# Up product of a SwiGLU FFN: stationary weights for nine of eleven chunks, high and low tokens side by side, and one preparation hook

## The chip, the cores and the metric

The kernel runs on one core of a Trainium2 chip. The metric is the device time of the core in microseconds (us), the median of several executions. Engines in the profile: PE is TensorE's matmul, PEld its weight load, DVE is VectorE, ACT ScalarE, POOL GpSimd, SP the engine whose queue issues the weight transfers.

## The reference

256 tokens of 1024 features pass two layers. Each layer is a SwiGLU FFN, a mixer, and a second FFN, each with a residual and a layer norm. What matters here:

```python
def swiglu_ffn(x, w_up, w_down):
    gate, up = jnp.split(x @ w_up, 2, axis=-1)       # (1024, 2 * 2816)
    return (jax.nn.silu(gate) * up) @ w_down         # (2816, 1024)

# in each of two layers
x = layer_norm(ALPHA * x + 0.5 * swiglu_ffn(x, ffn1_w_up[l], ffn1_w_down[l]), ...)
x = layer_norm(ALPHA * x + hybrid_mixer(x, ...), ...)
x = layer_norm(ALPHA * x + 0.5 * swiglu_ffn(x, ffn2_w_up[l], ffn2_w_down[l]), ...)

# in the mixer's state-space branch, per group of channels
a_bar = jnp.exp(lam * dt)
b_bar = ((a_bar - 1.0) / lam)[:, :, None] * lax.complex(b_re, b_im)
```

## The kernel before

**Numbers.** Every factor of a large product is split into a high and a low part (fp32r). A product is high x high, high x low and low x high, all added in PSUM. Weights come from HBM in slots of 128 x 1024 fp32 (two transfers of 256 KB) into `raw` (4 slots); ScalarE copies the high part into `whi` (`split_hi`, line 430), VectorE subtracts for the low part into `wlo` (`split_lo`, line 1246). The ring of split slots holds 8, which is two chunks of the up product; a slot is free when TensorE counts `pe_used`. The tokens' parts are `xh` and `xl`, feature-major: `xh[:, k, token]`.

**Up product.** The 2816 gate and 2816 up features are cut into 11 chunks of 256 + 256 (4 weight slots each). The tokens are stationary: for each of two token tiles `t` and each of 8 `k` tiles, three matmuls of 512 columns (256 gate, 256 up) go to bank `2 * b + t` (`up_pass`, lines 744 to 746 inside `split_mm`), `b` being the chunk's parity. ScalarE takes silu of the gate half (line 453), VectorE multiplies by the up half into `h` (line 1274), tokens on the partitions. TensorE then transposes `h` (`h_transpose`, line 768, four transposes of 128 x 128), a chunk late, into bank `4 + b`; ScalarE copies the high part `hh` (line 444), VectorE subtracts for `hl` (line 1264). Chunks 0 to 2 are written out, 3 to 10 run in a loop of 4 passes with two chunks each. In ScalarE's and VectorE's chunk the four splits for two chunks ahead stand behind the first token tile's operation and ahead of the second's. The opening of the first FFN loads and splits as it goes; the other FFNs begin with `first_chunks`, where the chunks 0 and 1 take turns by token tile.

**Down product.** 22 weight slots; per slot `k`, 12 matmuls of 512 columns with `hh`, `hl` stationary, into the banks `ACC[t]` and the next. The last 8 slots are finished for token tile 0 first (`late_pass`), so that its norm runs beside the rest. The norm is on VectorE, its reciprocal root (`rstd`, line 1671) on GpSimd, and the normalized tokens are transposed for the next stage into the banks `XT`.

**Preparation of the state-space matrices.** GpSimd works in order. In the first FFN of layer 0 (for layer 0) and in the second FFN of layer 0 (for layer 1) it runs `prepare`: in the first, the table of attention biases (`gather_bias`, line 1681, 31 operations); then the angles (waiting for VectorE's `clamp`, line 1355), ScalarE's sine (line 464), coefficients, powers of the rotation in `tab_c` and `tab_s` by doubling (operations of up to 128 x 512), and then per quarter of the channels `b_bar` and its rotated form (`prepare_b`) and two rows of `c_t`. After a quarter TensorE transposes the four parts and forms the direct term (`prepare_quarter`, line 923 ff.), at the slots k = 2, 6, 11 of the down product and in `late_pass`; ScalarE copies to `b_t`, VectorE to `k0_t`. `b_bar` holds one quarter, so GpSimd waits for TensorE between quarters. Behind `prepare`, on the same engine, stands the `rstd` of the FFN.

## Time and profile before

| | us |
|---|---|
| median of 3 executions | 1118.52 (1117.92 to 1119.52) |
| profiled execution, its span from the first to the last instruction | 1117.5 |
| TensorE busy in it | 1105.8 |
| VectorE busy | 752.0 |
| ScalarE busy | 561.1 |
| GpSimd busy | 391.1 |
| mean granted TensorE clock | 0.999 |

The profile is of one execution. The span leaves out what lies around the first and the last instruction; of the profiled execution only the span is given, and the median of the others is 1.0 above it. A line number in a row is that of the kernel before; a line can be that of a helper. Matmuls are pipelined: the duration of one is longer than the distance between the starts of two, and it is the starts that tell what a stream of them costs.

### The profile page before, as it was taken

The page shows a single profiled execution, that of the slowest core. Times are in us where ns is not written, and L with a number is a line of the kernel's source. Part 1 is how long each engine was busy: PE and PEld are TensorE (multiplying, and loading weights), DVE is VectorE, ACT ScalarE, POOL GpSimd, SP SyncE. Part 2 cuts the span into 40 slices and gives each one's busy share as a digit, 9 for nine tenths or more (in the row PEclk, how much of TensorE's full clock was granted, in tenths as well). Part 3 has the DMA queues.
Part 4 walks back from the last instruction along what each step waited for, and adds up shares of the span by engine and source line. Part 5 has one row for each costly group of instructions (what it writes and reads, how often), then busy time and mean ns, then how long its engine had stood idle before and what let it go on. Part 6 is the DMA issues. An engine that isn't in the chain of part 4 may idle for free.

```text
span 1117.5 us, 17726 instructions
## 1 busy us (share of the span) xinstructions
PE 1105.8 (99%) x5979; PEld 917.9 (82%) x5979; DVE 752.0 (67%) x1073; ACT 561.1 (50%) x805; POOL 391.1 (35%) x560
## 2 busy tenths in 40 slices
PE   9999999999999999999999999999999999999997
PEld 7788888997788888888888888889877888888886
DVE  6657755789977865675575555467898787565544
ACT  6545433674873554543344544336748645453540
POOL 4889975107700188998500000011275000000001
PEclk9999999999999999999999999999999999999999
DMA  9776753644565577565367575536535666657541
GB/s 287 242 228 208 247 176 113 211 136 137 157 223 192 166 224 242 184 221 187 112 201 227 159 245 192 192 91 226 164 112 160 209 199 210 211 172 241 189 150 38
DMA packets 158655, 208.95 MB, mean 187 GB/s; under 512 B 12760, under 2 KB 107128, under 8 KB 158592
## 3 DMA queue, kind: packets, MB, share of 16 engines
q1 hardware_dynamic: 155232, 202.29, 56.7%
q10 hardware_dynamic: 2592, 3.67, 1.2%
q0 software_dynamic: 768, 2.17, 0.6%
q8 instruction: 37, 0.61, 0.2%
q14 instruction: 26, 0.21, 0.1%
HBM read 207.02 MB, written 1.06 MB: 186 GB/s over the span
## 4 chain that ended last, share of the span: by engine, by line
PE 82%; DVE 8%; ACT 3%; issue 3%; DMA 2%; SPq 1%; POOLq 0%; POOL 0%; DVEq 0%; ACTq 0%
PE ps L744 25%; PE ps L746 25%; PE ps L745 25%; DVE wlo L1246 4%; PE ps L768 2%; DMA raw<-in_ffn_w_up 1%; DVE score L1441 1%; ACT whi L430 1%; DMA raw<-in_w_in 1%; PE ps L758 1%; PE ps L986 1%; DVE gates L1413 1%; PE ps L1123 1%; PE ps L1125 1%; PE ps L1126 1%
## 5 line engine op out<-in xcount | busy, mean ns | idle before, releaser
L1246 DVE TENSOR_TENSOR wlo<-raw,whi 128x1024 fp32r<-128x1024 f32 (+1 forms) x371 | 475.7, 1298 | 188.4 <-ACT whi L430 174.2
L430 ACT CAST whi<-raw 128x1024 fp32r<-128x1024 f32 (+1 forms) x371 | 384.7, 1044 | 287.1 <-PE ps L746 225.2
L744 PE MATMUL ps<-whi,xh 128*128 128x512 f32 x976 | 384.4, 394 | 0.2 <-DVE wlo L1246 0.2
L746 PE MATMUL ps<-whi,xl 128*128 128x512 f32 x976 | 377.8, 387 | 0.0
L745 PE MATMUL ps<-wlo,xh 128*128 128x512 f32 x976 | 377.4, 387 | 0.0
L744 PEld LDWEIGHTS ps<-whi,xh 128*128 128x128 f32 x976 | 183.3, 188 | 39.0 <-issue 3.4
L746 PEld LDWEIGHTS ps<-whi,xl 128*128 128x128 f32 x976 | 183.2, 188 | 37.8
L745 PEld LDWEIGHTS ps<-wlo,xh 128*128 128x128 f32 x976 | 183.5, 188 | 34.9
L1671 POOL TENSOR_TENSOR rstd<-var_eps,cst 128x1 f32<-128x1 f32 x12 | 18.2, 1518 | 529.8 <-DVE var_eps L1295 520.7
L744 PE MATMUL ps<-whi,hh 128*128 128x512 f32 (+1 forms) x355 | 139.5, 393 | 0.0
L746 PE MATMUL ps<-whi,hl 128*128 128x512 f32 (+1 forms) x355 | 137.7, 388 | 0.0
L745 PE MATMUL ps<-wlo,hh 128*128 128x512 f32 (+1 forms) x355 | 137.6, 388 | 0.0
L1274 DVE SCALAR_TENSOR_TENSOR h<-silu,ps 128x256 f32<-128x256 f32 x88 | 36.4, 416 | 97.6 <-ACT silu L453 97.6
L453 ACT ACTIVATE silu<-ps 128x256 f32<-128x256 f32 x88 | 33.0, 379 | 134.9 <-PE ps L746 134.8
L746 PEld LDWEIGHTS ps<-whi,hl 128*128 128x128 f32 x355 | 66.7, 188 | 13.9
L744 PEld LDWEIGHTS ps<-whi,hh 128*128 128x128 f32 x355 | 66.7, 188 | 13.5
L745 PEld LDWEIGHTS ps<-wlo,hh 128*128 128x128 f32 x355 | 66.7, 188 | 13.1
L1840 POOL TENSOR_TENSOR h_st<-tab_c,gates 128x512 f32<-128x512 f32 x8 | 10.3, 1294 | 115.3 <-DVE wlo L1246 88.6
L1647 POOL TENSOR_TENSOR small<-small 128x16 f32<-128x16 f32 x102 | 38.2, 375 | 8.5 <-ACT small L464 0.7
L1123 PE MATMUL ps<-xh,whi 128*128 128x256 f32 x128 | 37.4, 292 | 0.0
L1125 PE MATMUL ps<-xl,whi 128*128 128x256 f32 x128 | 36.2, 283 | 0.0
L1126 PE MATMUL ps<-xh,wlo 128*128 128x256 f32 x128 | 36.1, 282 | 0.0
(195 smaller groups left out, 1209.3 us busy)
## 6 DMA issues: line engine op xcount, KB each, us to landing
raw<-in_ffn_w_up SPq DMA_DIRECT2D x351, 256.0 KB, 4.0
raw<-in_ffn_w_down SPq DMA_DIRECT2D x176, 256.0 KB, 3.1
raw<-in_w_in SPq DMA_DIRECT2D x128, 256.0 KB, 3.4
raw<-in_w_branch SPq DMA_DIRECT2D x32, 256.0 KB, 3.3
raw<-in_w_out SPq DMA_DIRECT2D x32, 256.0 KB, 3.8
bias_g<-bias_rows ACTq DMA_DIRECT2D x16, 192.0 KB, 3.7
raw<-in_w_in SPq DMA_DIRECT2D x16, 148.0 KB, 2.3
affine<-in_ln_g SPq DMA_DIRECT2D x4, 512.0 KB, 5.6
```

What stands on the lines that cost most here:

```text
L430: nc.scalar.copy(whi[:, s % RING, 0:w], raw[:, s % RAW, 0:w]).then_inc(S["hi_done"], 1)
L453: nc.scalar.activation(silu[:, t, :], ps[:, 2 * b + t, 0:CW], ACT.Silu).then_inc(S["silu_done"], 1)
L744: nc.tensor.matmul(o, ah, bh, start=start, stop=False)
L745: nc.tensor.matmul(o, ah, bl, start=False, stop=False)
L746: return nc.tensor.matmul(o, al, bh, start=False, stop=stop)
L768: ins = nc.tensor.transpose(ps[:, 4 + b, k * SEQ + i * P:k * SEQ + (i + 1) * P], h[:, b, i, k * P:(k + 1) * P], ident[:, :])
L1123: nc.tensor.matmul(o, hi, xh[:, k, :], start=k == 0 and m % 2 == 0, stop=False, skip_group_check=True)
L1125: nc.tensor.matmul(o, hi, xl[:, k, :], start=False, stop=False, skip_group_check=True)
L1126: ins = nc.tensor.matmul(o, lo, xh[:, k, :], start=False, stop=k == KT - 1, skip_group_check=True)
L1246: nc.vector.tensor_tensor(wlo[:, s % RING, 0:w], raw[:, s % RAW, 0:w], f32(whi[:, s % RING, 0:w]), ALU.subtract).then_inc(S["split_done"], 1)
L1274: nc.vector.scalar_tensor_tensor(out=h[:, b, t, :], in0=silu[:, t, :], scalar=0.5, in1=ps[:, 2 * b + t, CW:2 * CW], op0=ALU.mult, op1=ALU. ...
L1647: ins = nc.gpsimd.tensor_tensor(o, a, b, f)
```

## The change

Chunks 0 and 1 of each up product stay as they are (`OLD_C`). From chunk 2 on the weights are stationary: for each `k` tile and each of 2 x 2 weight tiles of 128 features, one matmul of 512 columns streams the high and the low tokens, which now lie side by side in `x_hl`, against the high weights, and one of 256 columns streams the high tokens against the low weights, into the first half of the same bank. A chunk fills four banks (`UP_BANKS`). The result has features on the partitions already, so that `h` isn't transposed; the two halves of each bank are added first: ScalarE copies the second halves to `silu` and `h[:, 0]`, VectorE adds them in PSUM, ScalarE takes silu, VectorE multiplies in PSUM, ScalarE copies `hh`, VectorE subtracts for `hl`. The transposes of chunks 0 and 1 move into chunk 2. A feature chunk waits until the chunk two before it is split (`h_split`), and the down product waits for chunk 9.

The banks `ACC`, `XT` and the projection's second pair move. GpSimd's preparation is put in another order: angles, the transfers of B and C, then the table of biases, coefficients, all four quarters of B (in place in `b_raw` for the rotated parts), all of C, and last the tables, with `h[:, 1]` as their scratch and two operations fewer for each of six doublings. `clamp` stands first in VectorE's FFN, `negate_c` behind chunk 2. TensorE's four hooks become `turn_b` at k = 5 and `direct_terms` at k = 9; VectorE waits for `tab_ready` ahead of the first use of the tables in the mixer.

```diff
+OLD_C = 2
+TURN_H = {0: 0, 2: 1}
...
-    xh = sb("xh", [P, KT, SEQ], F32R)
-    xl = sb("xl", [P, KT, SEQ], F32R)
+    x_hl = sb("x_hl", [P, KT, 2, SEQ], F32R)
+    xh, xl = x_hl[:, :, 0, :], x_hl[:, :, 1, :]
...
-    b_bar = place("b_bar", [P, 4, P])
+    b_bar = place("b_bar", [P, NQ, 2, P])
...
-    ACC = [2, 6]
-    XT = [4, 6]
+    ACC = [2, 4]
+    XT = [0, 6]
+    UP_BANKS = [(0, 6), (2, 4)]
...
+    def by_features(f, c):
+
+        return (NC_UP - OLD_C) * f + c - OLD_C
+
+    def halves(b, g):
+
+        banks = slice(UP_BANKS[b][g], UP_BANKS[b][g] + 2)
+        return ps[:, banks, 0:SEQ], ps[:, banks, SEQ:2 * SEQ]
...
+            def token_chunk(f, s, c):
                 for t in range(NT):
-                    wait_up(act, i, f, s, c, t)
...
+                    wait_up(act, f, s, c, t)
+                    if c > 0:
+
+                        act.wait_ge(S["h_ready"], 2 * by_tokens(f, c) + t - 1)
+                    nc.scalar.activation(silu[:, t, :], ps[:, 2 * c + t, 0:CW], ACT.Silu
                                          ).then_inc(S["silu_done"], 1)
-                    if t == 0:
+                    if t == (1 if f == 0 and c == 0 else 0):
                         for q in range(4):
-                            split_hi(i, s + RING + q)
-                if not first:
-                    h_hi(f, c - 1, 1 - b)
+                            split_hi(0, s + RING + q)
+                if c > 0:
+                    h_hi(f, c - 1)
+
+            def feature_chunk(i, f, s, c, b):
+
+                split_hi(i, s + RING)
+                split_hi(i, s + RING + 1)
+                act.wait_ge(S["pe_used"], used(s + 4) + RING * i)
+                nc.scalar.copy(silu[:, :, :], halves(b, 0)[1]).then_inc(S["gate_low"], 1)
+                nc.scalar.copy(h[:, 0, :, :], halves(b, 1)[1]).then_inc(S["up_low"], 1)
+                act.wait_ge(S["gate_sum"], by_features(f, c) + 1)
+                nc.scalar.activation(silu[:, :, :], halves(b, 0)[0], ACT.Silu).then_inc(S["gate_silu"], 1)
+                split_hi(i, s + RING + 2)
+                act.wait_ge(S["up_h"], by_features(f, c) + 1)
+                nc.scalar.copy(hh[:, bass.ds(2 * c, 2), :], halves(b, 1)[0]).then_inc(S["hh_done"], 1)
+                split_hi(i, s + RING + 3)
...
-                nc.scalar.copy(b_t[:, :, q, :], ps[:, 0, :].rearrange("p (v n) -> p v n", v=4)
+                nc.scalar.copy(b_t[:, q, :, :], ps[:, TURNED_B[q], :].rearrange("p (v n) -> p v n", v=4)
...
-                for c in range(PEEL):
-                    up_chunk(0, f, s0 + 4 * c, c, c % 2, first=c == 0)
+                for c in range(OLD_C):
+                    token_chunk(f, s0 + 4 * c, c)
                     if c == 1 and prep is not None:
                         prepare_angles(prep)
+                h_hi(f, OLD_C - 1)
+                for c in range(OLD_C, PEEL):
+                    feature_chunk(0, f, s0 + 4 * c, c, c % 2)
...
                 for k in range(HK - RING):
                     splits(s0 + UP_Q + RING + k, 1)
-                    if k == 5:
-                        h_hi(f, NC_UP - 1, (NC_UP - 1) % 2)
-                    if prep is not None and k in PREP:
-                        prepare_b(prep, PREP[k])
-                if prep is not None:
-                    prepare_b(prep, NQ - 1)
+                    if prep is not None and TURN_B_AT <= k < TURN_B_AT + NQ:
+                        prepare_b(prep, k - TURN_B_AT)
...
+            def feature_chunk(i, f, s, c, b, first=False):
+
+                if first:
+                    pe.wait_ge(S["h_ready"], 2 * by_tokens(f, 0) + NT)
+                else:
+                    pe.wait_ge(S["h_split"], steps(f, c - 2) + 1)
+                for q in range(4):
+                    wait_split(s + q, i)
+                    for kk in range(2):
+                        k = 2 * q + kk
+                        for g in range(2):
+                            for m in range(2):
+                                bank, at = UP_BANKS[b][g] + m, kk * 512 + g * CW + m * P
+                                nc.tensor.matmul(ps[:, bank, :], w(whi, s + q, at, at + P), x_hl[:, k, :, :],
+                                                 start=k == 0, stop=False)
+                                ins = nc.tensor.matmul(ps[:, bank, 0:SEQ], w(wlo, s + q, at, at + P), xh[:, k, :],
+                                                       start=False, stop=k == KT - 1)
+                    ins.then_inc(S["pe_used"], 1)
+                    if first and q in TURN_H:
+                        h_transpose(f, TURN_H[q])
...
-                up_pass(0, 0, 4, 1, 1, 0, False)
-                up_pass(0, 0, 4, 1, 1, 1, False)
-                h_transpose(0, 0, 0, False)
+                up_pass(4, 1, 0)
+                up_pass(4, 1, 1)
...
-                up_pass(0, f, s, 0, 0, 0, False, None, stage)
-                up_pass(0, f, s + 4, 1, 1, 0, False, lambda: x_transpose(stage, 1))
-                up_pass(0, f, s, 0, 0, 1, False, None, stage)
-                up_pass(0, f, s + 4, 1, 1, 1, False)
-                h_transpose(f, 0, 0, False)
+                up_pass(s, 0, 0, None, stage)
+                up_pass(s + 4, 1, 0, lambda: x_transpose(stage, 1))
+                up_pass(s, 0, 1, None, stage)
+                up_pass(s + 4, 1, 1)
...
-                if prep is not None:
-                    prepare_quarter(prep, f, NQ - 1)
...
                 if stage is not None:
+                    if prep is not None:
+                        pe.wait_ge(S["bt_ready"], NQ * (prep + 1))
+                        pe.wait_ge(S["k0_ready"], prep + 1)
                     x_transpose(stage, 0)
...
+            def turn_b(l, f):
+
+                pe.wait_ge(S["bbar_ready"], NQ * (l + 1))
+                pe.wait_ge(S["h_split"], steps(f, NC_UP - 1) + 1)
+                for q in range(NQ):
+                    for v in range(4):
+                        ins = nc.tensor.transpose(ps[:, TURNED_B[q], v * P:v * P + P], bar(q, v), ident[:, :])
+                    ins.then_inc(S["bt_done"], 1)
+
+            def direct_terms(l):
+
+                pe.wait_ge(S["bt_ready"], NQ * (l + 1))
+                pe.wait_ge(S["ct_ready"], l + 1)
+                for q in range(NQ):
+                    for v in range(2):
+                        for r in range(4):
+                            rows = slice(32 * r, 32 * r + 32)
+                            ins = nc.tensor.matmul(ps[rows, 0, 32 * q:32 * q + 32], b_bar[:, q, v, rows],
+                                                   c_t[:, v, 4 * q + r, :], start=v == 0, stop=v == 1)
                 ins.then_inc(S["k0_done"], 1)
 
...
                 s = s0 + UP_Q
+                pe.wait_ge(S["h_split"], steps(f, NC_UP - 2) + 1)
                 for k in range(HK - RING):
-                    if k % 2 == 0:
-                        pe.wait_ge(S["h_split"], steps(f, k // 2) + 1)
                     wait_split(s + k)
                     for t in range(NT):
                         ins = wide_k(s + k, k, t, hh, hl, ACC[t], HK - 1)
                     ins.then_inc(S["pe_used"], 1)
-                    if k == 5:
-                        h_transpose(f, NC_UP - 1, (NC_UP - 1) % 2)
-                    if prep is not None and k in PREP:
-                        prepare_quarter(prep, f, PREP[k])
+                    if prep is not None and k == TURN_B_AT:
+                        turn_b(prep, f)
+                    if prep is not None and k == DIRECT_AT:
+                        direct_terms(prep)
                 late_pass(f, s, HK - RING, HK, hh, hl, following, prep)
...
+            def feature_chunk(i, f, s, c, b):
+
+                split_lo(i, s + RING)
+                split_lo(i, s + RING + 1)
+                dve.wait_ge(S["gate_low"], by_features(f, c) + 1)
+                nc.vector.tensor_tensor(halves(b, 0)[0], halves(b, 0)[0], silu[:, :, :], ALU.add
+                                        ).then_inc(S["gate_sum"], 1)
+                dve.wait_ge(S["up_low"], by_features(f, c) + 1)
+                nc.vector.tensor_tensor(halves(b, 1)[0], halves(b, 1)[0], h[:, 0, :, :], ALU.add
+                                        ).then_inc(S["up_sum"], 1)
+                split_lo(i, s + RING + 2)
+                dve.wait_ge(S["up_sum"], by_features(f, c) + 1)
+                dve.wait_ge(S["gate_silu"], by_features(f, c) + 1)
+                nc.vector.scalar_tensor_tensor(out=halves(b, 1)[0], in0=silu[:, :, :], scalar=0.5, in1=halves(b, 1)[0],
+                                               op0=ALU.mult, op1=ALU.mult).then_inc(S["up_h"], 1)
+                split_lo(i, s + RING + 3)
                 dve.wait_ge(S["hh_done"], steps(f, c) + 1)
                 k = bass.ds(2 * c, 2)
-                nc.vector.tensor_tensor(hl[:, k, :], ps[:, 4 + b, :].rearrange("p (k n) -> p k n", k=2),
-                                        f32(hh[:, k, :]), ALU.subtract).then_inc(S["h_split"], 1)
...
+                nc.vector.tensor_tensor(hl[:, k, :], halves(b, 1)[0], f32(hh[:, k, :]), ALU.subtract
+                                        ).then_inc(S["h_split"], 1)
...
-                for c in range(PEEL):
-                    up_chunk(0, f, s0 + 4 * c, c, c % 2, first=c == 0, early=c < 2)
-                    if c == 0 and prep is not None:
-                        clamp(prep)
+                if prep is not None:
+                    clamp(prep)
+                for c in range(OLD_C):
+                    token_chunk(f, s0 + 4 * c, c)
+                h_lo(f, OLD_C - 1)
+                for c in range(OLD_C, PEEL):
+                    feature_chunk(0, f, s0 + 4 * c, c, c % 2)
+                if prep is not None:
+                    negate_c(prep)
...
                 for k in range(HK - RING):
                     splits(s0 + UP_Q + RING + k, 1)
-                    if k == 5:
-                        h_lo(f, NC_UP - 1, (NC_UP - 1) % 2)
-                    if k == 0 and prep is not None:
-                        negate_c(prep)
-                    if prep is not None and k in PREP:
-                        prepare_k0(prep, PREP[k])
-                if prep is not None:
-                    prepare_k0(prep, NQ - 1)
...
+                    dve.wait_ge(S["tab_ready"], l + 1)
                 if q >= 2:
...
-                if l == 0:
-                    gather_bias()
                 pool.wait_ge(S["par_landed"], 16 * (l + 1))
...
                 op(m(5), m(4), k(12), ALU.add, S["angle_ready"])
+                pool.dma_start(b_raw[:, :, :, :], A["ssm_b_rows"][l]).then_inc(S["b_landed"], 16)
+                pool.dma_start(c_t[:, 0:2, :, :], A["ssm_c_rows"][l]).then_inc(S["c_landed"], 16)
+                if l == 0:
+                    gather_bias()
                 pool.wait_ge(S["sincos_ready"], l + 1)
...
+
+                pool.wait_ge(S["b_landed"], 16 * (l + 1))
+                pool.wait_ge(S["ct_ready"], l + 1)
+                for q in range(NQ):
+                    prepare_b(q)
+                for q in range(NQ):
+                    js = slice(4 * q, 4 * q + 4)
+                    cmul(c_t[:, 2, js, :], c_t[:, 3, js, :], col(11, js), col(12, js), c_t[:, 0, js, :],
+                         c_t[:, 1, js, :], -1, S["ca_ready"])
+                    pool.wait_ge(S["ca_ready"], NQ * l + q + 1)
+
+                pool.wait_ge(S["ht_done"], OLD_C * (l + 1))
+                now, then = (18, 19), (21, 22)
...
-                        pr = m(18)[:, js].unsqueeze(2).to_broadcast([P, step, n])
-                        pi = m(19)[:, js].unsqueeze(2).to_broadcast([P, step, n])
-                        t = b_bar[:, :, :].rearrange("p v n -> p (v n)")[:, 0:step * n].rearrange(
+                        pr = m(now[0])[:, js].unsqueeze(2).to_broadcast([P, step, n])
+                        pi = m(now[1])[:, js].unsqueeze(2).to_broadcast([P, step, n])
+                        t = h[:, 1, :, :].rearrange("p t n -> p (t n)")[:, 0:step * n].rearrange(
...
-                        op(s1, s1, t, ALU.add)
+                        op(s1, s1, t, ALU.add, S["tab_ready"] if 2 * n == HALF and j + step == NJ else None)
                     n *= 2
                     if n < HALF:
-                        square(m(21), m(22), m(18), m(19))
-                        op(m(18), m(21), k(14), ALU.mult)
-                        op(m(19), m(22), k(14), ALU.mult)
...
+                        square(m(then[0]), m(then[1]), m(now[0]), m(now[1]))
+                        now, then = then, now
...
+TURN_B_AT, DIRECT_AT = 5, 9
+TURNED_B = [0, 1, 6, 7]
...
```

## Rows read from the trace of the kernel before

**Rows 1.** The page: busy time of each engine; granted clock in 40 slices

```profile
PE 1105.8 (99%) x5979; PEld 917.9 (82%) x5979; DVE 752.0 (67%) x1073; ACT 561.1 (50%) x805; POOL 391.1 (35%) x560
...
PEclk9999999999999999999999999999999999999999
```

**Rows 2.** Chain that ended last, first FFN: start us, us, what

```profile
41.11 0.44 PE ps L768 x4
...
120.66 0.44 PE ps L768 x4
```

**Rows 3.** TensorE's timeline: start us, us, engine, line, operation; then a weight-load group

```profile
250.82 0.39 PE L745 MATMUL ps<-wlo,xh 128*128 128x512 f32 x1
...
259.88 0.39 PE L746 MATMUL ps<-whi,xl 128*128 128x512 f32 x1
...
240.21 0.28 PE L1126 MATMUL ps<-xh,wlo 128*128 128x256 f32 x1
...
247.16 0.40 PE L744 MATMUL ps<-whi,xh 128*128 128x512 f32 x1
...
212.21 0.39 PE L746 MATMUL ps<-whi,xl 128*128 128x512 f32 x1
212.43 0.29 PE L744 MATMUL ps<-whi,xh 128*128 128x296 f32 x1
...
L744 PEld LDWEIGHTS ps<-whi,xh 128*128 128x128 f32 x976 | 183.3, 188 | 39.0 <-issue 3.4
```

**Rows 4.** TensorE's timeline in the opening and at a preparation hook

```profile
28.48 0.39 PE L746 MATMUL ps<-whi,xl 128*128 128x512 f32 x1
29.53 0.66 PE L768 MATMUL ps<-ident,h 128*128 128x128 f32 x4 [0.65 <-DVE h L1274]
...
140.51 0.60 PE L923 MATMUL ps<-ident,b_bar 128*128 128x128 f32 x4
...
141.32 0.50 PE L744 MATMUL ps<-whi,hh 128*128 128x512 f32 x1
```

**Rows 5.** Groups by line and shape: count, busy us, mean ns, idle before

```profile
L430 ACT CAST whi<-raw 128x1024 fp32r<-128x1024 f32 x363 | 379.1, 1052 | 281.7 <-PE ps L746 222.1 <-DMA raw<-in_ffn_w_up 28.4 <-DMA raw<-in_w_in 27.9
...
L1264 DVE TENSOR_TENSOR hl<-ps,hh 128x512 f32 x32 | 21.8, 681 | 0.0
...
L520 ACT ACTIVATE gates<-ps 128x512 f32<-128x512 f32 x16 | 9.5, 595 | 3.8 <-PE ps L746 3.8
```

**Rows 6.** Windows, line 1246 alone: stretch, length, busy us, clock, DMA, GB/s

```profile
95.00:129.00 34.00, 20.90 (x12) 1.00 0.75 247
131.00:182.00 51.00, 21.75 (x17) 1.00 0.57 186
...
590.00:690.00 100.00, 44.38 (x37) 1.00 0.62 197
```

**Rows 7.** Timeline of VectorE (cast, clamp) and of GpSimd, first FFN

```profile
21.65 0.21 DVE L1623 CAST ident_bf<-ident 128x128 bf16<-128x128 f32 x1
...
29.39 0.17 DVE L1355 TENSOR_SCALAR small<-params 128x16 f32<-128x16 f32 x1
...
12.96 10.54 POOL L1681 TENSOR_TENSOR bias_sb<-bias_tab,cst 8x166 f32<-8x166 f32 x31 [3.35 <-DMA bias_tab<-in_rel_bias_t]
...
141.59 0.40 POOL L1782 TENSOR_TENSOR b_bar<-small,b_raw 128x128 f32<-128x128 f32 x1 [2.40 <-PE ps L929]
...
168.50 0.40 POOL L1782 TENSOR_TENSOR b_bar<-small,b_raw 128x128 f32<-128x128 f32 x1 [2.68 <-PE ps L929]
...
187.86 1.49 POOL L1671 TENSOR_TENSOR rstd<-var_eps,cst 128x1 f32<-128x1 f32 x1 [5.61 <-DVE var_eps L1295]
```

**Rows 8.** Transfers issued between 380 and 395: KB each, median us to landing

```profile
params<-in_ssm_params POOLq DMA_DIRECT2D x1, 24.0 KB, 3.6
```

**Rows 9.** VectorE's and GpSimd's timelines around 56

```profile
55.79 0.68 DVE L1264 TENSOR_TENSOR hl<-ps,hh 128x512 f32 x1
...
56.00 0.81 POOL L1647 TENSOR_TENSOR small<-small 128x16 f32<-128x16 f32 x3
```

171 lines of the change are left out of this document (67 added, 104 removed).

## The prediction

> **What bounds the kernel now.** I read the page first: its busy line and the row of the granted clock [rows 1]. TensorE is busy 99% of the span at a granted clock of nine tenths or more in every slice, 0.999 in the mean, which is the 2.4 GHz level. The second view is the chain that ended last, over the up product of the first FFN [rows 2]: the chain returns to the four transposes of line 768 once per chunk, seven periods from 41.11 to 120.66, so 11.364 us a chunk. So what counts is the time TensorE needs for the instructions themselves, and whether the other engines keep ahead of it. The third view is its timeline, from which the cost of one matmul follows by counting starts [rows 3]. From 250.82 to 259.88 there are 40 intervals of 512 columns: 0.2265 us each. From 240.21 to 247.16 there are 58 of 256 columns: 0.1198. The difference, 0.1067 for 256 columns, is 2.4 GHz; what is left, 13 ns, belongs to each matmul whatever its width. The last views are the durations on VectorE and ScalarE and the timeline of GpSimd, for what must stay hidden.
>
> **The up product.** A chunk before: 48 matmuls of 512, 48 x 0.2265 = 10.87; the rest of the 11.364, 0.49, is its four h transposes with the restart behind them. A feature chunk after: per k tile four weight tiles, each with a 512 matmul (high and low tokens side by side) and a 256 one; 32 x (0.2265 + 0.1198) = 11.08. The columns are the same 24,576; 16 matmuls more cost 16 x 13 ns = 0.21, and the 0.49 of transposes goes. Gain 0.28 a chunk. Chunks 2 to 10 change, in four FFNs: 36 x 0.28 = 10.1 us. The two transposes kept per FFN now stand inside chunk 2, at the same price. The unshown part is widths that take turns. The rows show each direction once: a 296 starts 0.22 after a 512, and a 512 starts at 247.16, 0.12 behind the last 256, like any other [rows 3]. So I add nothing. Bounds: nothing, or a weight load that the short matmul does not cover (rival 2).
>
> The Trainium skill, TensorE: Matmul & The Clock Gate, section "Back-to-back issue gap", gives a warm gap of N/2.4 + 2.5 ns. By it the 16 extra matmuls cost 0.04 instead of 0.21 a chunk, an estimate of some 6 us more gain; the trace does not agree, with 13 ns at both widths, and the sum goes by the trace.
>
> **The opening.** Before, chunk 1's last matmul starts at 28.48 and the transposes of chunk 0 wait until 29.53 for line 1274 [rows 4]: 29.53 - 28.48 - 0.23 = 0.82 lost, because ScalarE does the second silu of chunk 0 only behind four splits. After, that silu goes ahead of the splits in the first FFN, chunk 2 starts with plain matmuls, and its first transposes come 2.8 us later. Gain 0.8; between 0 (if the second transpose, at about 37.5, waits as long for chunk 1's silu) and 0.8.
>
> **The one hook.** Before, four hooks a layer each take 141.32 - 140.51 = 0.81 [rows 4] and a restart, some 0.14 by the remainder above. After there are two, with the same transposes and small matmuls: two restarts fewer in each of two preparations, 0.6 us in all. The waits inside (all of bt_ready at k = 9, one 2.7 us tile after ScalarE's last copy) should be met; bounds 0 and 0.6, I take 0.6.
>
> **What must stay hidden: VectorE and ScalarE per chunk.** ScalarE gets two copies of 128x512 and a silu and copy of 512; line 520 (tanh, PSUM, 512) takes 0.60 and a split 1.05. VectorE gets two sums, the product and the low half, all 512 columns with one operand in PSUM, as line 1264 does in 0.68 [rows 5]. Two of them write PSUM, which no VectorE row shows at 512; the nearest row is line 1264, which writes SBUF, and I take 0.68; for the loop to pass TensorE's 11.08 it would need 0.25 more on each of four. A split on VectorE takes 44.38 / 37 = 1.20 with GpSimd idle, 21.75 / 17 = 1.28 while it makes B and C, and 20.90 / 12 = 1.74 while it makes the big tables [rows 6]. The serial loop of a chunk: four splits 4.8, four other operations 2.72, the wait for silu and the third split of ScalarE (0.60 + 1.05 - 0.68 = 0.97), the wait for hh and the fourth (0.60 + 1.05 = 1.65): 10.1 us, 10.5 with 1.28, against 11.08. It holds, with 0.6 to 1.0 to spare. Counted from the end of a chunk, hl comes after some 9 us, and chunk c+2 needs it at 11.08: no wait at the bank, and none at the down product, which needs chunk 9. With 1.74 the loop would be 12.3, but the tables now come last, behind B and C, mostly beside the down product, where TensorE takes 12 x 0.2265 = 2.7 us for each split.
>
> **GpSimd.** Before, its first preparation ends 5.61 ahead of the rstd at 187.86, at 182.25 [rows 7]. After: the clamp comes ahead of chunk 0 on VectorE, just behind the cast at 21.65, instead of 29.4, so the angles start 7.5 earlier; bias building (10.54, and its transfer 0.6) moves behind them, +11.1; twelve small operations of 0.27 go [rows 9], -3.2. That is 182.7, less the three waits for TensorE between the quarters, of which the first is 2.40 and the last 2.68, some 5 together: about 178. The rstd is due at 187.86 - 0.8 - 2.5 - 0.3 = 184. Cover of about 6 us; without it, a late rstd holds VectorE's norm and behind it the x transposes, us for us. The sine now comes before the bias, so ScalarE gets it earlier. In the second preparation (second FFN of layer 0) no bias is built and the cover grows. There the clamp holds VectorE for the parameters, 3.6 us [rows 8] from the moment the tokens are ready, and behind it queue the first product and four splits; chunk 2 needs them 10.9 us after that moment, and they are done after 3.6 + 0.4 + 4 x 1.3 + 0.4 = 9.6. Hidden; 1.3 to spare. The B and C transfers only move ahead.
>
> Of the added VectorE operations the rows say that they do not stop GpSimd: three small operations ran in 0.81, their free pace, from 56.00, while line 1264 ran from 55.79 [rows 9]. The Trainium skill, SBUF — State Buffer, section "SBUF: two separate sides", has the port pair of the two engines locked by a VectorE operation with two SBUF inputs; the added ones have one in PSUM, so by that rule too GpSimd would keep its pace, and the trace agrees.
>
> **Moved banks** (ACC, XT, projection) add no wait in code and the readers of the banks are the same operations: nothing. Cover gone, a wait there would be one PSUM read, 0.7, in four transitions.
>
> **Sum.** -10.1 - 0.8 - 0.6 = -11.5; I keep 0.3 for waits at chunk 2: -11.2. The span goes from 1117.5 to 1106.3, and the median, 1.0 above the span, from 1118.5 to **1107.3 us**.
>
> **Rivals.** (1) VectorE and ScalarE become the bound. One thing does it: the serial loop takes more than the 10.1 to 10.5 worked out. Every 0.1 beyond 11.08 costs 36 x 0.1 = 3.6 us; at 11.39 the gain is gone, beyond it the kernel is slower; at 12.3 (splits beside big tables throughout) it is 36 x 1.22 - 1.4 = +42.5: 1161. For it: 0.6 is little and VectorE's writes into PSUM are not shown. Against: the durations above, and only half of the FFNs have GpSimd at work. Chance 0.11. (2) The weight load before each 512 matmul is not covered by the short matmul: 0.188 for a load [rows 3] against 0.107 of streaming, 0.08 x 32 = 2.6 a chunk, +92 less 11, 1199. Against: 58 intervals of 0.1198 with a load each, the last of them up to a 512. Chance 0.04. (The TensorE page, section "LDWEIGHTS", gives the load as columns/1.2, 107 ns: it would just be covered.) (3) Part is given back: GpSimd ends after 184 and the rstd is late (6 us of cover used up, then 1 us lost for 1 us late, twice at most), or chunk 2 waits in the opening and at the transitions: 1110 to 1116. Chance 0.16. (4) No change: the loop settles at about 11.36, as long as a chunk was, 1117 to 1120. Chance 0.05. The forecast itself: 0.64, with 1105 to 1110 as its own range (0.28 a chunk is good to 0.05, the small terms to 1.4).
>
> **How the numbers follow.** A measurement here can tell 0.2%, 2.2 us, from no change. Faster: forecast and rival 3, 0.80. Same: 0.05. Slower: rivals 1 and 2, 0.15. The range takes forecast and rival 3, with its lower end at the optimistic terms: 1104 to 1116.
>
> **What would show it.** Right: starts of chunks 11.08 apart, pairs of 0.2265 and 0.1198, no TensorE wait on h_split or on h (line 768) at 29; rstd waiting for VectorE, not the reverse. Wrong: TensorE idle at the first matmul of a feature chunk, released by VectorE's hl; a pair above 0.35; an rstd that starts long after its variance.

## The result, and the profile after

The kernel after takes **1106.24 us** (median of 4, 1105.84 to 1109.28) and the kernel before, on the same chip, 1118.89 (1117.92 to 1119.52). The ratio is 0.9894 with a 95% interval from 0.988 to 0.9908. The forecast was 1107.3, with 1104 to 1116 as its range. The executions of the kernel after lie in two groups: the three others have spans of 1104.0 to 1104.6, the profiled one has 1107.5. In each of them the time is 1.8 above the span; the 1.0 by which the prediction went from span to median compares two executions of the kernel before.

The page of the kernel after: the busy line, the granted clock, and the two groups of the new up product (busy us, mean ns, idle before).

```profile
PE 1097.4 (99%) x6411; PEld 929.9 (84%) x6411; DVE 779.0 (70%) x1085; ACT 587.5 (53%) x841; POOL 386.6 (35%) x536
...
PEclk9999999999999999999999999999999999999999
...
L835 PE MATMUL ps<-x_hl,whi 128*128 128x512 f32 x1152 | 404.4, 397 | 0.0
L837 PE MATMUL ps<-x_hl,wlo 128*128 128x256 f32 x1152 | 321.4, 279 | 0.0
```

TensorE is still the bound: 99% busy at the upper level of its clock, with 432 matmuls more and 8.4 us less of busy time than in [rows 1]. All its waits in the span together come to 2.6 us; none is for the low half of h, and the wait of 0.65 on h in [rows 4] is gone. TensorE's waits in the kernel after (us in total, times, longest):

```profile
PE ps L1257 <- DVE k_t L1660: 1.3, 1, 1.3
PE ps L1079 <- ACT ps L627: 0.7, 2, 0.5
PE ps L1100 <- ACT prob_t L635: 0.4, 1, 0.4
PE ps L847 <- ACT whi L755: 0.2, 1, 0.2
```

TensorE's timeline of the kernel after, at the opening, over one chunk of the first FFN and over one chunk of the second:

```profile
28.56 0.39 PE L779 MATMUL ps<-whi,x_hl 128*128 128x512 f32 x1
28.79 0.39 PE L835 MATMUL ps<-x_hl,whi 128*128 128x512 f32 x1
...
63.09 0.39 PE L835 MATMUL ps<-x_hl,whi 128*128 128x512 f32 x1
63.32 0.27 PE L837 MATMUL ps<-x_hl,wlo 128*128 128x256 f32 x1
...
74.18 0.39 PE L835 MATMUL ps<-x_hl,whi 128*128 128x512 f32 x1
...
424.97 0.40 PE L835 MATMUL ps<-x_hl,whi 128*128 128x512 f32 x1
...
436.27 0.40 PE L835 MATMUL ps<-x_hl,whi 128*128 128x512 f32 x1
```

Chunk 2 starts 0.23 behind the last matmul of chunk 1, with no wait; in [rows 4] it was 1.05 to the transposes. A chunk of the first FFN, 63.09 to 74.18, takes 11.09: 32 pairs of 0.3466, which is the 0.2265 and 0.1198 of [rows 3]. A chunk of the second FFN, 424.97 to 436.27, takes 11.30: 32 pairs of 0.3531, with the same instructions, no wait and the same granted clock (1.00 in stretches of 80 us and more inside each of the four up products). This is the one thing that no step of the prediction had. The third FFN goes at 11.09, the fourth at 11.31.

VectorE's timeline over the same chunk of the first FFN. A chunk ends at 74.18; its low half of h (line 1338) starts at 82.07, done 8.6 us behind that end, and the second chunk behind it needs it at 85.28.

```profile
75.00 0.70 DVE L1325 TENSOR_TENSOR ps<-ps,silu 128x512 f32<-128x512 f32 x1 [0.80 <-ACT silu L486]
75.61 0.69 DVE L1328 TENSOR_TENSOR ps<-ps,h 128x512 f32<-128x512 f32 x1
77.30 1.23 DVE L1287 TENSOR_TENSOR wlo<-raw,whi 128x1024 fp32r<-128x1024 f32 x1 [1.00 <-ACT whi L450]
78.44 0.69 DVE L1333 SCALAR_TENSOR_TENSOR ps<-silu,ps 128x512 f32<-128x512 f32 x1
80.84 1.30 DVE L1287 TENSOR_TENSOR wlo<-raw,whi 128x1024 fp32r<-128x1024 f32 x1 [1.71 <-ACT whi L450]
82.07 0.68 DVE L1338 TENSOR_TENSOR hl<-ps,hh 128x512 f32 x1
```

The writes into PSUM, for which [rows 5] had no row, take 0.69 to 0.70, like the write into SBUF at 0.68. VectorE sits idle 0.80 before its first sum: it waits for ScalarE's copy of the second halves, which waits for the product. It is ahead.

GpSimd's timeline at the end of the first preparation: the last table ends at 178.76 (178 was forecast), and the rstd waits 4.75 for VectorE's variance, as it waited 5.61 in [rows 7].

```profile
177.47 1.29 POOL L1707 TENSOR_TENSOR tab_s<-tab_s,h 128x512 f32<-128x512 f32 x1
183.50 1.54 POOL L1731 TENSOR_TENSOR rstd<-var_eps,cst 128x1 f32<-128x1 f32 x1 [4.75 <-DVE var_eps L1353]
```

### The profile page after: what moved, and what is told of

The parts are those of the page before. It is cut to its first block, busy times and chain, and to the rows that moved or that the text cites. A ratio compares the mean times of both kernels' runs of the same rounds, so it can differ in the third digit from the quotient of the medians.

```text
span 1107.5 us, 18440 instructions
## 1 busy us (share of the span) xinstructions
PE 1097.4 (99%) x6411; PEld 929.9 (84%) x6411; DVE 779.0 (70%) x1085; ACT 587.5 (53%) x841; POOL 386.6 (35%) x536
## 3 DMA queue, kind: packets, MB, share of 16 engines
HBM read 207.02 MB, written 1.06 MB: 188 GB/s over the span
## 4 chain that ended last, share of the span: by engine, by line
PE 84%; DVE 7%; ACT 3%; issue 3%; DMA 2%; SPq 1%; POOLq 0%; POOL 0%; DVEq 0%; ACTq 0%
PE ps L835 24%; PE ps L777 14%; PE ps L779 14%; PE ps L778 14%; PE ps L837 12%; DVE wlo L1287 3%; DMA raw<-in_w_in 1%; DVE score L1501 1%; DMA raw<-in_ffn_w_up 1%; PE ps L791 1%; ACT whi L450 1%; PE ps L1027 1%; PE ps L1164 1%; DVE gates L1473 1%; PE ps L1166 1%
## 5 line engine op out<-in xcount | busy, mean ns | idle before, releaser
L835 PE MATMUL ps<-x_hl,whi 128*128 128x512 f32 x1152 | 404.4, 397 | 0.0
L837 PE MATMUL ps<-x_hl,wlo 128*128 128x256 f32 x1152 | 321.4, 279 | 0.0
L835 PEld LDWEIGHTS ps<-x_hl,whi 128*128 128x128 f32 x1152 | 216.2, 188 | 51.8
L837 PEld LDWEIGHTS ps<-x_hl,wlo 128*128 128x128 f32 x1152 | 217.0, 188 | 0.2
L777 PE MATMUL ps<-whi,x_hl 128*128 128x512 f32 (+1 forms) x400 | 156.7, 392 | 0.1
L778 PE MATMUL ps<-wlo,x_hl 128*128 128x512 f32 (+1 forms) x400 | 153.1, 383 | 0.0
L779 PE MATMUL ps<-whi,x_hl 128*128 128x512 f32 (+1 forms) x400 | 153.1, 383 | 0.0
L777 PEld LDWEIGHTS ps<-whi,x_hl 128*128 128x128 f32 x400 | 75.1, 188 | 17.6 <-issue 3.6
L779 PEld LDWEIGHTS ps<-whi,x_hl 128*128 128x128 f32 x400 | 75.1, 188 | 14.8
L778 PEld LDWEIGHTS ps<-wlo,x_hl 128*128 128x128 f32 x400 | 75.2, 188 | 13.3
L486 ACT COPY silu<-ps 128x512 f32<-128x512 f32 x36 | 21.1, 587 | 82.0 <-PE ps L837 82.0
L492 ACT CAST hh<-ps 128x512 f32 (+1 forms) x36 | 21.2, 588 | 73.6 <-DVE ps L1333 73.6
```

Source lines behind the costliest of these rows:

```text
L486: nc.scalar.copy(silu[:, :, :], halves(b, 0)[1]).then_inc(S["gate_low"], 1)
L492: nc.scalar.copy(hh[:, bass.ds(2 * c, 2), :], halves(b, 1)[0]).then_inc(S["hh_done"], 1)
L777: nc.tensor.matmul(o, ah, bh, start=start, stop=False)
L778: nc.tensor.matmul(o, ah, bl, start=False, stop=False)
L779: return nc.tensor.matmul(o, al, bh, start=False, stop=stop)
L835: nc.tensor.matmul(ps[:, bank, :], w(whi, s + q, at, at + P), x_hl[:, k, :, :], start=k == 0, stop=False)
```

## The experiments

### The same kernels a second time

> The changed kernel as it is, a second profile. In the first one a pair of 512 and 256 took 0.3465 us in the first and third FFN and 0.3533 in the second and fourth, where the up product kept to the slower step from its second h transposes to its end; the other three spans were 3 us shorter. Theory A: the slower step belongs to an execution, not to the code; then this profile shows another set of FFNs with it, each costing 8 chunks x 32 x 7 ns = 1.8 us against a span without any of 1104. Theory B: it belongs to the second FFN of a layer (no GpSimd work beside its up product), and the same two FFNs show it again, with a span of 1107.5. The time: 1106 by either.

Measured: 1107.95 us (1105.55 to 1109.53), ratio 0.9906 (0.989 to 0.9923); its profile has a span of 1103.8. TensorE's timeline at the second FFN of this profile:

```profile
423.95 0.40 PE L835 MATMUL ps<-x_hl,whi 128*128 128x512 f32 x1
424.18 0.28 PE L837 MATMUL ps<-x_hl,wlo 128*128 128x256 f32 x1
424.30 0.39 PE L835 MATMUL ps<-x_hl,whi 128*128 128x512 f32 x1
424.53 0.27 PE L837 MATMUL ps<-x_hl,wlo 128*128 128x256 f32 x1
424.64 0.40 PE L835 MATMUL ps<-x_hl,whi 128*128 128x512 f32 x1
```

Two pairs from 423.95 to 424.64 take 0.69, and all four up products go at 11.09. So the longer step belongs to an execution, not to the code (theory A); theory B falls. It costs 130.18 - 128.51 = 1.67 us for an up product, taken between the x transposes ahead of the second FFN and the first matmul of its down product in the two profiles, and the two spans differ by 3.7: twice that, and 0.4 elsewhere.

A second profile of the kernel before stands beside it.

> The kernel before as it is, a second profile. The first mixer lasts 175.27 us in its first profile, with a wait of 1.0 of TensorE on ScalarE in the attention, and 174.0 to 174.8 in ten profiles of the changed kernel and its variants, where the same wait is 0 to 0.6; the second mixer lasts 174.5 before and 174.1 to 174.7 after. Theory A (the wait comes and goes between executions; the change has no part in it): 174 to 174.8 here. Theory B (the moved banks or the earlier preparation shorten it): 175.2 again. The four down products and the chunks of 11.364 as they were: 60.19 with hooks, 56.38 without.

Measured: 1118.25 us, span 1116.4, first mixer 174.28. Theory A: the wait of 1.0 on ScalarE belonged to the first profile of before, and the 0.9 by which the mixer is shorter after is no part of the gain. The up and down products are the same to 0.1, but for the first down product, 60.60 in place of 60.19, where a wait of 0.21 for GpSimd stands at a hook. So the difference to explain is 1116.4 - 1103.8 = 12.6 us with the shorter step, and 1.67 less for each up product in the longer one.

### The side by side undone

```diff
-nc.tensor.matmul(ps[:, bank, :], w(whi, s + q, at, at + P), x_hl[:, k, :, :], start=k == 0, stop=False)
+nc.tensor.matmul(ps[:, bank, 0:SEQ], w(whi, s + q, at, at + P), xh[:, k, :], start=k == 0, stop=False)
+nc.tensor.matmul(ps[:, bank, SEQ:2 * SEQ], w(whi, s + q, at, at + P), xl[:, k, :], start=k == 0, stop=k == KT - 1,
+                 skip_group_check=True)
```

> In the feature chunks each 512 matmul (high and low tokens side by side) is done as two of 256, so the columns stay and 32 matmuls a chunk are added. Theory of the prediction (13 ns for each matmul whatever its width): three steps of 0.1198 = 0.3594 for a pair of 0.3465, chunk 11.50 instead of 11.09, 36 x 32 x 13 ns = +15 us, 1121. Rival (a matmul costs hardly more than its columns, 2 to 3 ns over): +3, 1109. Rival (what counts is the load of weights, and a second load of the same weights is not hidden behind 256 columns): a step of 0.19 for the added ones, +80, 1185.

Measured: 1120.78 us, ratio 1.0013 (1.0004 to 1.0023), span 1118.9. The low half of each bank is started as a sum of its own here, which changes the sums; the time is what is read. Its timeline, from one pair of the kernel after's columns to the next:

```profile
62.43 0.28 PE L835 MATMUL ps<-x_hl,whi 128*128 128x256 f32 x1
62.55 0.28 PE L837 MATMUL ps<-x_hl,whi 128*128 128x256 f32 x1
62.67 0.28 PE L839 MATMUL ps<-x_hl,wlo 128*128 128x256 f32 x1
62.79 0.28 PE L835 MATMUL ps<-x_hl,whi 128*128 128x256 f32 x1
```

Three steps of 0.12 take 0.36, a chunk 11.52 in all four FFNs, and the span grows by 1118.9 - 1103.8 = 15.1, the forecast number. Each of these matmuls costs 13 ns beside its columns; the rival with 2 to 3 ns falls. So does the third: each of these 256 matmuls has a weight load of its own, and the steps of 0.12 leave no room for one that is not covered.

### One and three VectorE operations more

```diff
+for room in (halves(b, 1)[1], halves(b, 0)[1], halves(b, 0)[0])[:1]:   # three in the other kernel
+    nc.vector.tensor_tensor(room, halves(b, 1)[0], f32(hh[:, k, :]), ALU.subtract)
 nc.vector.tensor_tensor(hl[:, k, :], halves(b, 1)[0], f32(hh[:, k, :]), ALU.subtract)
```

> One VectorE operation more in each of the 36 feature chunks, of the kind and size of the low half of h (512 columns, one operand in PSUM, 0.6 from start to start), just ahead of it, written to a part of PSUM that is free by then. Theory of the prediction (VectorE and ScalarE have 0.6 to 1.0 us to spare in a chunk of 11.09; the profile after shows VectorE idle 0.8 ahead of its first sum): hidden, 1106 to 1107. Rival (the loop is already as long as the product): +0.6 x 36 = +22, 1128.

> Three such operations in each of the 36 feature chunks, 1.8 us. Theory of the prediction: 0.8 of them are hidden and the rest shows, 1.0 x 36 = +36 us, 1142, with TensorE waiting for the splits or for the low half of h. Rival (loop already the bound): +65, 1171. Rival (much more to spare than the 0.8 of the idle row, because the ring of weights lends time): under +10.

Measured: 1108.96 us with one (1107.52 to 1109.32), which the runs do not tell from the kernel after: the four up products of its profile, from the first matmul of chunk 2 to the first of the down product, take 102.53, 100.86, 100.86 and 102.52, the same two lengths as without the operation. With three 1128.22 (ratio 1.0081, 1.0064 to 1.0098). VectorE's timeline with three, two chunks of the first FFN and two of the third:

```profile
75.10 0.68 DVE L1340 TENSOR_TENSOR hl<-ps,hh 128x512 f32 x1
...
87.10 0.68 DVE L1340 TENSOR_TENSOR hl<-ps,hh 128x512 f32 x1
...
626.38 0.68 DVE L1340 TENSOR_TENSOR hl<-ps,hh 128x512 f32 x1
...
638.03 0.68 DVE L1340 TENSOR_TENSOR hl<-ps,hh 128x512 f32 x1
```

VectorE's loop is now the bound, and its period can be read: 11.65 where GpSimd is idle, 12.00 where it works. Less the three operations of 0.60 that is 9.85 and 10.2. TensorE waits for the low half of h at the chunk starts (0.45 at 75.90). So the loop has 0.9 to 1.2 us to spare in a chunk of 11.09. The idle time ahead of the first sum says nearly the same, if it is read in each stage: 0.80 above in the first FFN, and in the third, where GpSimd is idle, as follows in the kernel after and, second, with one operation more:

```profile
625.15 0.70 DVE L1325 TENSOR_TENSOR ps<-ps,silu 128x512 f32<-128x512 f32 x1 [1.16 <-ACT silu L486]
```

```profile
625.02 0.70 DVE L1325 TENSOR_TENSOR ps<-ps,silu 128x512 f32<-128x512 f32 x1 [0.55 <-ACT silu L486]
```

With three operations this wait is gone, while the two waits for ScalarE's splits stay at 1.00 and 1.71 a chunk in all three kernels. The 36 us that I expected came out as 20 to 22 for two reasons. I took the 0.80 of a chunk with GpSimd at work for all 36. And VectorE starts each FFN ahead (8.6 behind the end of a chunk, where 11.1 is in time), so that TensorE waits for the first time at the fourth of the nine chunks, at 63.90. The four up products are 6.7, 7.3, 3.4 and 3.4 longer than 100.86. Another 1.8 stands in the second down product (60.22 in place of 58.46): it begins behind a wait of 1.92 for the low half of h, and soon after, from 505.4 to 508.8, the granted clock is 0.50, the level of 1.2 GHz.

### The opening's order undone

```diff
-if t == (1 if f == 0 and c == 0 else 0):   # ScalarE and VectorE
+if t == 0:
```

> The one condition of the opening is undone: on ScalarE and VectorE the four splits of chunk 0 of the first FFN come ahead of its second silu and product again. Theory of the prediction: chunk 2's first matmul, which waits for both products of chunk 0, starts at about 29.5 with a wait on VectorE's h of 0.6 to 0.8 ahead of it, where it started at 28.7 without one. Rival (what the opening gained came of other parts, the transposes having gone to a later place): no wait, first matmul at 28.7.

Measured: 1110.13 us in a single execution. TensorE's timeline of this kernel has the wait back:

```profile
29.68 0.50 PE L835 MATMUL ps<-x_hl,whi 128*128 128x512 f32 x1 [0.67 <-DVE h L1311]
```

From chunk 1's last matmul at 28.62 that is 1.06, where the kernel after has 0.23: 0.83. It is the row that shows it, not the time, as two of this profile's four up products have the longer step. The later place of the transposes alone gains nothing here, since chunk 2 itself waits for both products of chunk 0.

### The hooks in two parts each

```diff
-turn_b at k == 5; direct_terms at k == 9
+turn_b for quarters 0, 1 at k == 5 and 2, 3 at k == 7; direct_terms for 0, 1 at k == 9 and 2, 3 at k == 11
+VectorE takes the direct terms at k == 11
```

> The transposes of B in two parts (behind tiles 5 and 7) and the direct terms in two (behind 9 and 11), the same instructions, in both preparations. In the profile before, four hooks take 0.81 and 0.11 of restart each, 3.7 for a preparation; after, one of sixteen transposes and one of 64 small matmuls take 2.64 with their restarts. Theory A (what costs is the change from one kind of matmul to another, 12 before, 4 after, some 0.13 each): 8 changes here, +0.5, 3.2 for a preparation. Theory B (only restarts cost, 0.1 each, as the prediction had it): +0.2. Theory C (transposes and small matmuls of four quarters in a row run faster): +0.8 or more.

Measured: 1112.31 us in a single execution, with all four up products in the longer step; the first down product takes 58.82, where it takes 58.46 in the kernel after. TensorE's timeline at a part of the direct terms, first in the kernel after, then with two parts:

```profile
158.42 0.39 PE L779 MATMUL ps<-whi,hl 128*128 128x512 f32 x1
158.74 0.76 PE L974 MATMUL ps<-c_t,b_bar 128*32 128x32 f32 x64
159.43 0.51 PE L777 MATMUL ps<-whi,hh 128*128 128x512 f32 x1
159.77 0.39 PE L778 MATMUL ps<-wlo,hh 128*128 128x512 f32 x1
```

```profile
159.38 0.39 PE L779 MATMUL ps<-whi,hl 128*128 128x512 f32 x1
159.70 0.46 PE L974 MATMUL ps<-c_t,b_bar 128*32 128x32 f32 x32
160.09 0.50 PE L777 MATMUL ps<-whi,hh 128*128 128x512 f32 x1
160.43 0.39 PE L778 MATMUL ps<-wlo,hh 128*128 128x512 f32 x1
```

Two steps of 0.2265 taken off, 64 small matmuls cost 159.77 - 158.42 - 0.45 = 0.90 and 32 cost 160.43 - 159.38 - 0.45 = 0.60. By the line through these two sizes a block of small matmuls costs 0.30 before its size counts. Two blocks of eight transposes cost 2 x 0.88, one of sixteen 1.75: the same. In all +0.3 for a preparation (+0.36 in the first down product); in size that is nearest to theory B, but it is not a restart for every part: blocks of transposes cost none. Four blocks of small matmuls before against one after are 3 x 0.3 = 0.9 of the difference between 4 x 0.92 = 3.68 and 2.65; the last 0.1 was not taken apart.

### GpSimd's cover used up

```diff
+if n == HALF // 2 and j + step == NJ:      # last step of each table
+    for again in range(12):
+        op(t, s0, pr, ALU.mult)
 op(s1, s1, t, ALU.add, ...)
```

> Twelve GpSimd multiplications of 512 columns more in the last step of each table (repeats of one product, 1.1 to 2.1 us each), so GpSimd ends 13 us or more later in each preparation. Its cover in the two profiles after is 4.8 to 7.2 in the first preparation and 17 in the second. Theory of the prediction (past its cover GpSimd holds the rstd, and that the end, us for us, in the first preparation alone): the first rstd starts late, the x transposes behind it slip by 13 less the cover, +6 to +9 us, 1113 to 1116. Rival (the rstd has other slack): no change, 1106 to 1108. Rival (the longer GpSimd work slows the splits on VectorE and makes its loop the bound): the down product is slower too, +15 or more.

Measured: 1115.35 us, ratio 0.9966 (0.9955 to 0.9977). Timelines of this kernel, of GpSimd at the end of the first preparation, then of TensorE at the x transposes:

```profile
175.42 16.24 POOL L1707 TENSOR_TENSOR h<-tab_s,small 128x512 f32<-128x512 f32 x13
191.74 1.26 POOL L1707 TENSOR_TENSOR tab_s<-tab_s,h 128x512 f32<-128x512 f32 x1
192.96 0.57 POOL L1731 TENSOR_TENSOR rstd<-var_eps,cst 128x1 f32<-128x1 f32 x1
...
194.46 0.83 PE L791 MATMUL ps<-ident,x 128*128 128x128 f32 x4 [4.62 <-DVE x L1364]
```

The twelve repeats take 15.0 us, the rstd starts about 8 behind its variance (ready at 185.0), and TensorE loses 4.6. That is not all. Behind this wait its matmuls go slower, which no theory had:

```profile
195.80 0.78 PE L777 MATMUL ps<-whi,hh 128*128 128x512 f32 x1
196.37 0.63 PE L778 MATMUL ps<-wlo,hh 128*128 128x512 f32 x1
196.80 0.63 PE L779 MATMUL ps<-whi,hl 128*128 128x512 f32 x1
```

From 195.5 to 198.0 the granted clock is 0.50, the level of 1.2 GHz, and 512 columns take 0.43 from start to start in place of 0.2265. By 198.35 the step is 0.23 again. The first down product is 4.8 longer than in the second profile of the kernel after, the stage behind it 1.4: 6.2 for an rstd that is 8 late. The other 3.3 of the 9.3 between the spans (1113.1 and 1103.8) are the longer step in two up products, which has nothing to do with GpSimd and helped the time into the expected range.

So the mechanism of rival 3 is real, and only the first preparation pays (in the second the rstd still waits 3.0 for VectorE). But it is not us for us from a late rstd on, as the prediction had it: TensorE has 3 us of its own tiles left by then, so the cover is the 4.8 to 7.2 of the rows and some 3 more, and past it the clock takes a share too.

### What sets the longer step

In four kernels the instructions stay and their order changes: four 512 matmuls and then four 256 ones; the order turned round for every second weight tile, so that equal widths follow each other in twos; the first h transposes behind the second quarter; both sets of transposes together behind the third.

```diff
 for g in range(2):
     for m in range(2):
         ... 512 matmul with whi
+for g in range(2):
+    for m in range(2):
         ... 256 matmul with wlo
```

> In each k tile of a feature chunk the four 512 matmuls come first and the four 256 ones behind them; the same instructions, no more interruptions. In the profiles so far a pair takes 0.3465 or 0.3533 from one interruption of the up product (h transposes, a wait) to the next, 4 of 12 up products ended in the slower one, and the kernel that did three 256 in a row had one step, 11.52 a chunk, in all four. Theory A (the slower step needs the two widths in turns, pair by pair): all four up products at 11.08 a chunk, span 1104 in every execution, 1105.5. Theory B (any mixture keeps it): chunks of 11.09 or 11.31 again, 1106 to 1108. Theory C (a change of width costs by itself): fewer changes, chunks under 11.08.

```diff
-512 matmul, 256 matmul
+256 matmul, 512 matmul   # where m == 1 and k > 0
```

> For every second weight tile (but those of the first k tile) the 256 matmul comes ahead of the 512 one, so that matmuls of one width follow each other in twos: half as many changes of width. Theory A (the slower step belongs to the strict turn of the two widths): one step in all four up products, and no more than the 11.22 a chunk of four and four, 1104 to 1108, with less spread between executions than 3.5. Theory B (each change of width costs, 17 ns in two as with four and four): 0.3506 or more a pair, 1108. Theory C (mixture without effect): 0.3465 and 0.3533 as before.

```diff
-TURN_H = {0: 0, 2: 1}
+TURN_H = {1: 0, 2: 1}
```

> The first h transposes of chunk 2 behind its second quarter instead of its first, the second ones behind the third as they are. In the traces so far a pair in chunk 2 takes 0.353 from its start to the first transposes, then in one half of the up products 0.353 again and 0.3465 behind the second transposes, in the other half 0.3465 and then 0.353 to the end of the up product. Theory A (the step is drawn anew by chance at an interruption): 0.353 up to the first transposes, here for two quarters, and both steps behind the second, spans spread from 1104 to 1110. Theory B (the distance between the two interruptions decides): one step in all up products, spans together at 1104 (or 1110). The transposes themselves cost what they did.

```diff
-TURN_H = {0: 0, 2: 1}
+TURN_H = {2: (0, 1)}   # both sets behind the third quarter
```

> Both sets of h transposes of chunk 2 stand together behind its third quarter: one interruption of the up product in place of two, the same instructions. ScalarE and VectorE take the first set 6 us later, just ahead of the second, which they wait for anyway. Theory A (an interruption costs its restart, 0.13 beside the 0.40 of four transposes): chunk 2 shorter by some 0.13, 0.5 us over four FFNs, and the step behind it still one of two by chance: 1105 to 1109. Theory B (the second interruption, 16 pairs behind the first, is what changes the step; from one alone it stays as it begins, 0.353): all four up products at 11.31 a chunk, 1110. Theory C (one interruption always ends in the faster step): all four at 11.09, 1105, a version faster than both kernels.

Measured, up product in the profile from the first matmul of chunk 2 to the first of the down product:

| kernel | us, median (lowest to highest) | four up products, us |
|---|---|---|
| after, first and second profile | 1106.24; 1107.95 | 100.86, 102.53, 100.86, 102.52; four of 100.86 |
| four and four | 1109.45 (1108.35 to 1109.62) | 101.84, three of 101.86 |
| in twos | 1108.01 (1107.78 to 1109.02) | 101.85, three of 101.45 |
| first transposes later | 1112.27 (1110.46 to 1114.0) | 100.92, three of 102.61 |
| transposes together | 1106.19 (1105.28 to 1108.24) | 100.87, 100.86, 100.87, 102.63 |

TensorE's timeline with four and four, one group of eight:

```profile
60.14 1.09 PE L835 MATMUL ps<-x_hl,whi 128*128 128x512 f32 x4
61.07 0.63 PE L840 MATMUL ps<-x_hl,wlo 128*128 128x256 f32 x4
61.54 1.09 PE L835 MATMUL ps<-x_hl,whi 128*128 128x512 f32 x4
```

A group takes 1.40, so 0.3506 a pair, in all four FFNs and between the two steps of the kernel after. In twos, three of four up products agree at 101.45. The fourth, the first FFN's, is 0.40 longer, but not by its step: its second transposes wait for VectorE's h and start 0.59 behind the matmul before them, where 0.23 is usual, and the matmul behind them starts later by the rest.

```profile
37.42 0.66 PE L799 MATMUL ps<-ident,h 128*128 128x128 f32 x4 [0.19 <-DVE h L1318]
```

So the two steps go with the strict turn of the widths (theory A of both, except that four and four settled at 11.22 a chunk and not at 11.08), and an order without it gives one value near the middle and gains nothing. In the kernel after (two profiles) and in the five variants that keep its order and its transposes, 14 of 28 up products end in the longer step. All 28 start in the longer one. It can change at each of the two sets of transposes; in dve3 it changed at waits too. Where it does not get interrupted, it stays. The second set, 16 pairs behind the first, changes the step in 26 of the 28: in 14 from the longer to the shorter, and in 12, where the first set had already changed it to the shorter, back to the longer. In turn_q12, 8 pairs behind the first, it changes it in none of four. So the distance between the sets seems to decide what the second does, as far as these runs go. What decides at the first set is open, and with it what an up product ends in: theory B of turn_q12, one step in all four, falls, and so do theories B and C of both_q2, where three ended in the shorter step and one in the longer. Theory A's gain of 0.13 in both_q2 is not there either: eight transposes together cost what two sets of four do (100.87 against 100.86).

The spans of turn_q12 go from 1108.6 to 1112.2. Its profile, the lowest, has three longer steps, and 1103.8 + 3 x 1.67 = 1108.8 accounts for it; four make 1110.5, so the longest span has 1.7 that no profile shows. The kernel with the transposes together has a ratio of 0.9881 (0.9865 to 0.9898) and is not told from the kernel after; no version was found that beats it.

## Why the prediction was right

The time lies 1.1 us from the forecast, with the mechanism as written, but one term was mis-sized by 1.7 us and one was missing, with opposite signs: that it came so close is in part luck. The terms in a table: forecast, and measured stage by stage between the first profile of the kernel before and the second of the kernel after, in which all up products have the shorter step; without the mixers they come to 12.6 us, as the spans of the two second profiles do.

| term | forecast | measured |
|---|---|---|
| up product, and its last transposes in the down product | -10.1 | 4 x (-1.77 - 0.58) = -9.4 |
| opening | -0.8 | -0.8 |
| one hook, two preparations | -0.6 | 2 x -1.15 = -2.3 |
| waits kept | +0.3 | 0 |
| a second step of the pair | none | 0 here beside chunk 2; +1.67 for each up product that ends in it |

**The up product.** The pair of 0.3463 held to 0.0003 where the shorter step runs, and the h transposes of nine chunks went. The missing 0.7 is 36 chunks at 11.094 in place of 11.08, 0.5 us, and chunk 2, which is 1.02 longer than the others (12.11 - 11.09) in place of 2 x 0.49, 0.2 over four FFNs. Of the 1.02, 0.16 are its 24 pairs in the longer step, so a set of four transposes costs 0.43 there.

**Where it was off.** "The unshown part is widths that take turns ... So I add nothing" is the step that failed. I looked for a weight load that is not covered, and bounded the term by that and by nothing; the rows showed one change of width each way, and could not show a steady turn of them. The sign that I had named, a pair above 0.35, is there: 0.3531 in two FFNs of the first profile. With half of the up products in that step it takes back some 3.3 us; the other terms gave 1.3 beyond the forecast. An execution with none of it stands near 1105.6 and one with two such FFNs near 1109.4, and the forecast of 1107.3 lies between them.

**The hook.** I counted two restarts of 0.14. Each block of small matmuls that goes is worth 0.30, and three go in each preparation.

**Hidden work.** The loop of VectorE and ScalarE was put at 10.1 to 10.5 and is 9.85 to 10.2; rival 1 was 0.9 us a chunk away. GpSimd ended at 178.8 in the first profile and at 176.2 in the second, against 178; rival 3 needed another 8 to 10 us of GpSimd work. Rival 2, the weight load that a short matmul does not cover, is excluded by the steps of 0.12 with a load each; rival 4 by the same loop times.

**Two rules of the Trainium skill.** TensorE: Matmul & The Clock Gate, section "Back-to-back issue gap", has 2.5 ns beside the columns for a matmul taken by itself; the 1,152 matmuls added in the experiment cost 15.1 us, 13 ns each, so the measurement decides against it here. SBUF — State Buffer, section "SBUF: two separate sides", is not contradicted: beside the added operations, which have one operand in PSUM, GpSimd ended within 2 us of the forecast; no run here tests the rule by itself.

## What to carry to other kernels

Where the matrix engine is the bound and its clock is full, count matmuls and interruptions, not columns alone: here a matmul of 256 or 512 columns costs 13 ns beside its columns, four transposes in a stream 0.43 to 0.49 with the restart, and a block of tiny matmuls 0.3 before its size counts. Gather tiny matmuls into one block; for transposes it gained nothing. What another engine has to spare shows when work is added to its loop; the idle time at the head of the loop told it nearly, once it was read in each stage (0.80 and 1.16, against 0.9 and 1.2).

## What was not expected of the hardware

A steady turn of 512 and 256 columns runs at one of two steps, 0.3466 or 0.3531 a pair, at the same granted clock, and keeps its step from one interruption to the next; which one differs from execution to execution. Matmuls of one width have one step: three 256 in a row took 0.36 in all four up products. A TensorE that had waited 4.62 us in one run and 1.92 in another went on at a granted clock of 0.50 for a while, which cost 1.4 and 1.8 us more. VectorE's writes of 128x512 into PSUM take 0.69 to 0.70, as long as those into SBUF.
